# Weight loads of a mixture-of-experts block in pairs of 4 MB with rows of 32 KB, from the twelfth expert on

## The chip, the cores and the metric

The kernel runs on one core of a Trainium2 chip, alone. The metric is the device time of one execution in microseconds; "before" is the median of three runs. All data are fp32.

## The reference

One layer of a diffusion backbone over 256 latent tokens of width 1024, with 256 context tokens beside them: neighbourhood attention, then a mixture of experts in which each token goes to 4 of 32 experts.

```python
x = x + g1 * rms_norm(neighbourhood_attention(q, k, v, k_ctx, v_ctx, rpb) @ w_o, norm_g[1])
x = x + g2 * rms_norm(moe(modulate(rms_norm(x, norm_g[2]), sh2, sc2)), norm_g[3])

def clamped_swiglu_expert(xb, w_gu, b_gu, w_down, b_down):   # w_gu (1024, 2048), w_down (1024, 1024)
    gu = xb @ w_gu + b_gu
    gate = jnp.minimum(gu[..., :D_EXPERT], SWIGLU_LIMIT)
    up = jnp.clip(gu[..., D_EXPERT:], -SWIGLU_LIMIT, SWIGLU_LIMIT)
    return ((up + 1) * gate * jax.nn.sigmoid(gate * SWIGLU_ALPHA)) @ w_down + b_down
```

moe(): the router's logits, top 4, a softmax over them as gates; each token's output is the sum of its four experts' outputs by gate. Every expert's weights are used whatever the routing: 8 MB of w_gu and 4 MB of w_down each, 403 MB (decimal) over the 32.

## The kernel before

**Stages.** From 0 to about 250 us: the modulation vectors, projections, attention, the router. Then a loop over the 32 experts (`expert(e, ...)` on PE, numbered from 0 here), which takes the rest but for some 10 us at the end (combine, norm, store).

**Units.** An expert's weights come as six units of 2 MB, 16 KB in each of 128 partitions: units 0 to 3 are w_gu (256 of its rows each, two rows of 8 KB to a partition), units 4 and 5 are w_down (512 of its rows each, four rows of 4 KB to a partition). Unit u of expert e has the running number i = 6e + u, and unit number i is what "unit 154" means below. A unit's source is one contiguous piece of memory.

**Places.** There are 11 places of 16 KB per partition: six in the tensor `warena`, four in `parena`, one in `work`. Unit i goes to place `PLACE_AT[i % 11]`, an order that suits what earlier stages still hold in those tensors. So unit i comes into the place that unit i - 11 had.

**SP's queue** issues all weight loads, in order. For each unit (`load_expert`) it waits (1) that the unit that had the place has been used for the last time, in the last block of its expert (`wait_unit_used`, with the semaphores units_used, gu_ps and y_ps that PE raises), and (2) that the same unit of the expert before has landed, which keeps six units in flight. The last unit of all (191) is loaded in two halves, each with a semaphore of its own. Issues of the loop stand at L323 in the profile.

**PE's loop.** An expert's tokens are taken in blocks of 32; with the inputs at hand 32 experts have 47 blocks: expert 6 has five, 9 and 24 have three, 2, 7, 13, 17, 19, 20 and 21 have two, the others one. In each block, in this order: bias (L897), gate/up over eight chunks of 128 (L903, 16 matmuls a unit; PE waits for each unit's semaphore at its first chunk), combine of the block before (L851), gather of the next block's tokens (L837), the turn of the hidden vector (L927, L932), then the down product (L950), four chunks from unit 4, the turn of the gathered tokens (L844), and four chunks from unit 5. PE's matmuls work on four groups of 32 columns of the array at once (`PARTS`). In the last expert ten small matmuls on the identity (L913) follow each of the first three units.

```python
def landed(e, u):
    return 16 * (e + 1 + sum(1 for at, v in HALVED if v == u and at <= e))
...
if u < PLACES - UNITS:
    wait_unit_used(sp, u + 2 * UNITS - PLACES, before_last)
else:
    wait_unit_used(sp, u - (PLACES - UNITS), last)
sp.wait_ge(unit_in[u], landed(e - 1, u))
```

Of the kernel before, what the change touches and what calls it, by code (L numbers as in the profile page):

```python
# [21 lines left out]
P = 128  # L22
D = 1024
# [27 lines left out]
UNITS = 6  # L51
GU_UNITS = 4
PLACES = 11
PLACE_AT = (0, 1, 7, 8, 4, 5, 2, 3, 6, 9, 10)
UC = D // P
RING = 4
STEPS = 4 * KC // 2
# [4 lines left out]
def build(nc, x, c_cols, ctx, w_ada_first, w_ada, b_ada_cols, b_ada, norm_cols, norm_g, w_qkv, w_o, rpb,  # L62
          w_router, b_router, w_gu, b_gu, w_down, b_down, out):
    with ExitStack() as stack:
        def sb(name, shape, dt=F32):
            return stack.enter_context(nc.sbuf_tensor(name, shape, dt))
# [9 lines left out]


        with ExitStack() as first:
            w_lo_r, hT_hi_r, v_hi_r, hT_lo_r, _, k_hi_r = (
                first.enter_context(nc.sbuf_tensor(name, [P, words], F32R)) for name, words in  # L80
                (("w_lo_r", 16 * D), ("hT_hi_r", 4 * D), ("v_hi_r", 4 * D),
                 ("hT_lo_r", 4 * D), ("between_r", 4 * D), ("k_hi_r", 4 * D)))

        warena = sb("warena", [P, 24 * D])
        dn0 = 16 * D
        ada_pair = [[warena[:, (KC * h + 2 * i) * BANK:(KC * h + 2 * i + 2) * BANK] for i in range(KC // 2)]  # L90
# [52 lines left out]
        g2_row = sb("g2_row", [P, D])  # L143


        work = sb("work", [P, 7 * D])
        g1_row, sh2_row, a2_row = (work[:, i * D:(i + 1) * D] for i in range(3))
        ada_acc = work[:, 3 * D:4 * D]
        ada_rows = work[:, 3 * D:3 * D + BANK]
# [150 lines left out]

            return ap[:, h * BANK:(h + 1) * BANK].rearrange("p (q n) -> p q n", q=2)

        def unit_at(start, u):

            n = PLACE_AT[(start + u) % PLACES]
            for arena, places in ((warena, 6), (parena, 4), (work[:, 3 * D:], 1)):
                if n < places:
                    return arena[:, n * UNIT:(n + 1) * UNIT]
                n -= places

        x1_at = unit_at(E * UNITS, 0)[:, 0:TT * D].rearrange("p (t n) -> p t n", t=TT)

        def load_unit(sp, e, start, u):

            ex = bass.ds(e, 1)
            dst = unit_at(start, u)
            if u < GU_UNITS:
                src = w_gu[ex, 2 * u * P:2 * (u + 1) * P, :].rearrange("o (p c) n -> (o p) (c n)", c=2)
            else:
                half = u - GU_UNITS  # L320
                src = (w_down[ex, half * BANK:(half + 1) * BANK, :]
                       .rearrange("o (p c) n -> (o p) (c n)", c=4))
            sp.dma_start(dst, src).then_inc(unit_in[u], 16)  # L323

        def load_half(sp, e, start, u, c):

            if u < GU_UNITS:
                src = w_gu[e, 2 * u * P:2 * (u + 1) * P, :].rearrange("(p c) n -> p c n", c=2)[:, c, :]
            else:
                at = (u - GU_UNITS) * BANK  # L330
                src = (w_down[e, at:at + BANK, :]
                       .rearrange("(p c) n -> p c n", c=4)[:, 2 * c:2 * c + 2, :].rearrange("p c n -> p (c n)"))
            sp.dma_start(unit_at(start, u)[:, c * GU:(c + 1) * GU], src).then_inc(unit_in[u], 16)

        def landed(e, u):

            return 16 * (e + 1 + sum(1 for at, v in HALVED if v == u and at <= e))

        def wait_unit_used(sp, u, blocks):

            if u == GU_UNITS - 1:
                sp.wait_ge(gu_ps, blocks)
            elif u == UNITS - 1:
                sp.wait_ge(y_ps, blocks)
            else:

                sp.wait_ge(units_used, COUNTED * blocks + (u + 1 if u < GU_UNITS else u))
# [3 lines left out]
        def _(sp):  # L351
# [73 lines left out]
            sp.wait_ge(gates_ready, 1)  # L425
            load_half(sp, 1, UNITS, 4, 1)

            def load_expert(e, start, units):
                before_last = sp.value_load(first_block[0:1, bass.ds(e - 1, 1)], min_val=0, max_val=BLOCKS)
                last = sp.value_load(first_block[0:1, bass.ds(e, 1)], min_val=1, max_val=BLOCKS)  # L430
                for u in units:

                    if u < PLACES - UNITS:
                        wait_unit_used(sp, u + 2 * UNITS - PLACES, before_last)
                    else:
                        wait_unit_used(sp, u - (PLACES - UNITS), last)

                    sp.wait_ge(unit_in[u], landed(e - 1, u))
                    if (e, u) == (E - 1, UNITS - 1):
                        rows = w_down[e, BANK:2 * BANK, :].rearrange("(p c) n -> p c n", c=4)  # L440
                        for b in range(2):
                            sp.dma_start(unit_at(start, u)[:, b * GU:(b + 1) * GU],
                                         rows[:, 2 * b:2 * b + 2, :].rearrange("p c n -> p (c n)")
                                         ).then_inc(last_in[b], 16)
                    else:
                        load_unit(sp, e, start, u)

            sp.wait_ge(blocks_ready, 1)
            load_expert(1, UNITS, range(PLACES - UNITS, UNITS))
            for e in range(2, E):  # L450
                load_expert(e, UNITS * e % PLACES, range(UNITS))
            at = E * UNITS - PLACES
            last = sp.value_load(first_block[0:1, bass.ds(at // UNITS + 1, 1)], min_val=1, max_val=BLOCKS)
            wait_unit_used(sp, at % UNITS, last)
            sp.dma_start(x1_at, x1_kept.rearrange("(t p) n -> p t n", p=P)).then_inc(x1_back, 16)
# [90 lines left out]
        def _(pe):  # L546
# [282 lines left out]
            def part_rows(q):  # L829

                return slice(q * SLOTS, (q + 1) * SLOTS)

            def gather():

                for t in range(TT):
                    for q in range(PARTS):
                        mm = pe.matmul(xg_at[part_rows(q), :], sel[:, t, :],  # L837
                                       h2[:, t, q * PW:(q + 1) * PW], start=(t == 0), stop=(t == TT - 1))
                return mm

            def turn_gathered():
# [39 lines left out]

            def gate_and_up(rows, q):

                return rows.rearrange("p (b i j h c) -> p b i j h c", b=2, i=2, h=2, c=2)[:, :, q // 2, :, q % 2, :]

            next_end = pe.alloc_register("next_end")

            def expert(e, start, last=False):
# [4 lines left out]
                with pe.Fori(g_first, g_end) as g:  # L893
# [4 lines left out]
                    pe.wait_ge(xgT_sb, g + 1)  # L898
                    for k in range(KC):
                        if k % 2 == 0:  # L900
                            pe.wait_ge(unit_in[k // 2], landed(e, k // 2))
                        for q in range(PARTS):
                            mm = pe.matmul(gate_up[part_rows(q)], xgT[:, k % PC, k // PC, :],  # L903
                                           gate_and_up(unit[k // 2][:, k % 2 * GU:(k % 2 + 1) * GU], q),
                                           start=False, stop=(k == KC - 1))
                        if k % 2 == 1:
                            mm.then_inc(units_used if k < KC - 1 else gu_ps, 1)
                        if last and k % 2 == 1 and k < KC - 1:

# [27 lines left out]
                    for f in range(KC):  # L937
                        if f == KC // 2:

                            pe.wait_ge(xg_sb_ready, g + 3)  # L940
                            turn_gathered()
                        down = GU_UNITS + f // 4
                        if last and f >= 4:
                            if f % 2 == 0:
                                pe.wait_ge(last_in[f // 2 - 2], 16)
                        elif f % 4 == 0:
                            pe.wait_ge(unit_in[down], landed(e, down))
                        for q in range(PARTS):
                            c0 = (f % 4) * D + q * PW
                            mm = pe.matmul(y_at[part_rows(q), :], hidT[:, f % 2, f // 4 * 2 + f % 4 // 2, :],  # L950
                                           unit[down][:, c0:c0 + PW], start=(f == 0), stop=(f == KC - 1))
# [12 lines left out]
                    pe.reg_mov(this_first, this_end)  # L964
                    pe.reg_mov(this_end, next_end)
            for e in range(E):
                expert(e, UNITS * e % PLACES, last=(e == E - 1))
# [623 lines left out]
```

## Time and profile before

| | |
|---|---|
| median of 3 runs | 1193.46 us (1191.01 to 1194.05) |
| the profiled execution's own time | 1192.71 us |
| its span | 1190.2 us |
| PE busy | 988.3 us (83%) |
| DVE, ACT busy | 275.0 us, 251.9 us |
| DMA | 456.68 MB, mean 384 GB/s |
| granted TensorE clock, mean | 0.942 |

Busy time of PE is a sum over stages with different limits; it includes matmuls that are spread by waits. The span is what one execution took between its first and last instruction; the time of a run lies 2.5 us above it here. "SPq" is the queue of SyncE, which issues the loads. In the chain "DMA x<-y" is time for which the last-ending work waited for that transfer, counted from its issue. In a timeline "xN" merges N instructions, so a row's duration runs from the start of the first to the end of the last.

### The profile page before, as it was taken

Reading aid. Unit: us, or ns where it says so; the run is one execution under the profiler, and the core shown is the slowest. Engines: PE = TensorE matmul, PEld = TensorE weight load, DVE = VectorE, ACT = ScalarE, POOL = GpSimd, SP = SyncE. Lnnn points to the kernel's source line nnn. Section 1 sums busy time; section 2 is a strip of 40 time slices with the busy share of each in tenths; the row PEclk is TensorE's granted clock in tenths of the full one; section 3 lists DMA queues with packets and bytes.
Section 4 is the critical chain, followed back from the end, with each engine's and each line's share of the span. In section 5 each row is a group of like instructions: output and inputs, shape, how many; then the busy total and the mean of one; then the engine's idle time right before and its main releaser. Section 6 shows DMA issues by size and latency. Waiting matters only on the chain.

```text
span 1190.2 us, 23177 instructions
## 1 busy us (share of the span) xinstructions
PE 988.3 (83%) x9446; PEld 460.3 (39%) x9446; DVE 275.0 (23%) x703; ACT 251.9 (21%) x495; POOL 67.7 (6%) x96
## 2 busy tenths in 40 slices
PE   7999999989966799999857856777998779866666
PEld 5887754544421244444322322232443224322223
DVE  1488564251100011111100100010111011100002
ACT  2531264232211122222211211121222112211112
POOL 0122046310000000000000000000000000000000
PEclk9999999999988899999988988898999799988889
DMA  9996883899999955999999999999999999999996
GB/s 357 397 357 221 207 309 141 298 389 427 428 427 427 429 223 221 429 426 426 429 425 428 428 426 427 429 425 428 429 426 428 426 428 409 428 427 427 429 426 279
DMA packets 48059, 456.68 MB, mean 384 GB/s; under 512 B 6100, under 2 KB 8148, under 8 KB 22424
## 3 DMA queue, kind: packets, MB, share of 16 engines
q1 hardware_dynamic: 42824, 437.19, 88.7%
q0 software_dynamic: 5168, 18.48, 4.4%
q8 instruction: 55, 0.90, 0.3%
q14 instruction: 12, 0.10, 0.0%
HBM read 453.56 MB, written 2.10 MB: 383 GB/s over the span
## 4 chain that ended last, share of the span: by engine, by line
DMA 50%; PE 43%; DVE 3%; ACT 1%; issue 1%; SPq 1%; DVEq 0%; POOL 0%; ACTq 0%
DMA warena<-in_w_down 23%; DMA parena<-in_w_down 23%; PE psum L903 14%; PE psum L950 8%; PE psum L708 6%; DMA work<-in_w_down 2%; PE psum L594 2%; PE psum L851 2%; PE psum L837 2%; PE psum L680 1%; PE psum L725 1%; PE psum L796 1%; DMA warena<-in_w_ada_first 1%; PE psum L927 1%; PE psum L651 1%
## 5 line engine op out<-in xcount | busy, mean ns | idle before, releaser
L903 PE MATMUL psum<-warena,work 128*32 128x512 f32 x1712 | 232.9, 679 | 76.6 <-DMA warena<-in_w_gu 76.6
L903 PE MATMUL psum<-parena,work 128*32 128x512 f32 x1040 | 144.6, 685 | 48.5 <-DMA parena<-in_w_gu 48.5
L1490 DVE TENSOR_SCALAR work<-psum 128x256 f32<-128x256 f32 x47 | 20.0, 425 | 642.6 <-PE psum L903 642.6
L903 PEld LDWEIGHTS psum<-warena,work 128*32 128x32 f32 x1712 | 57.6, 115 | 231.8 <-issue 127.5
L1169 ACT ACTIVATE work<-work 128x256 f32<-128x256 f32 x47 | 19.6, 416 | 500.5 <-DVE work L1490 500.5
L950 PE MATMUL psum<-warena,work 128*32 128x256 f32 x1664 | 102.1, 382 | 17.3 <-DMA warena<-in_w_down 10.0
L903 PEld LDWEIGHTS psum<-parena,work 128*32 128x32 f32 x1040 | 34.9, 115 | 140.5 <-issue 93.0
L950 PE MATMUL psum<-parena,work 128*32 128x256 f32 x1152 | 71.7, 383 | 17.7 <-DMA parena<-in_w_down 12.3
L950 PEld LDWEIGHTS psum<-warena,work 128*32 128x32 f32 x1664 | 49.0, 109 | 55.2 <-ACT work L1171 12.5
L1169 ACT ACT_TABLE_LOAD x47 | 60.3, 1283 | 1.4 <-issue 0.5
L851 PE MATMUL psum<-work 32*128 32x256 f32 x768 | 57.1, 413 | 0.6 <-ACT work L1179 0.6
L851 PEld LDWEIGHTS psum<-work 32*128 32x128 f32 x768 | 36.0, 191 | 50.4 <-issue 49.0
L837 PE MATMUL psum<-h,work 128*32 128x256 f32 x768 | 51.5, 385 | 0.8 <-DVE work L1421 0.8
L950 PEld LDWEIGHTS psum<-parena,work 128*32 128x32 f32 x1152 | 34.0, 109 | 45.0 <-DMA parena<-in_w_down 14.1
L1421 DVE TENSOR_SCALAR work<-slot_no,pos 128x32 f32 (+1 forms) x96 | 18.7, 239 | 137.0 <-issue 137.0
L903 PE MATMUL psum<-work 128*32 128x512 f32 x256 | 36.9, 698 | 12.6 <-DMA work<-in_w_gu 12.6
L1179 ACT COPY work<-psum 128x256 f32<-128x256 f32 x47 | 17.5, 372 | 99.9 <-PE psum L950 99.9
L1176 ACT COPY work<-psum 128x256 f32<-128x256 f32 x47 | 17.5, 373 | 94.5 <-PE psum L844 94.5
L1171 ACT COPY work<-psum 128x256 f32<-128x256 f32 x47 | 17.5, 372 | 77.7 <-PE psum L927 77.7
L594 PE MATMUL psum<-parena,warena 128*128 128x256 f32 x128 | 29.5, 382 | 1.0 <-DVE parena L1221 1.0
L837 PEld LDWEIGHTS psum<-h,work 128*32 128x32 f32 x768 | 20.1, 109 | 25.3 <-issue 15.7
L1484 DVE TENSOR_SCALAR work<-slot_no,pos,gates 128x128 f32 x94 | 28.4, 344 | 0.6
(222 smaller groups left out, 1069.5 us busy)
## 6 DMA issues: line engine op xcount, KB each, us to landing
warena<-in_w_gu SPq DMA_DIRECT2D x66, 2048.0 KB, 29.3
parena<-in_w_gu SPq DMA_DIRECT2D x45, 2048.0 KB, 29.3
warena<-in_w_down SPq DMA_DIRECT2D x35, 2048.0 KB, 29.1
parena<-in_w_down SPq DMA_DIRECT2D x23, 2048.0 KB, 29.3
work<-in_w_gu SPq DMA_DIRECT2D x12, 2048.0 KB, 29.4
warena<-in_w_ada_first SPq DMA_DIRECT2D x16, 512.0 KB, 14.9
warena<-in_w_qkv SPq DMA_DIRECT2D x4, 2048.0 KB, 27.3
h<-in_w_ada POOLq DMA_DIRECT2D x16, 512.0 KB, 5.1
```

Source lines behind the costliest of these rows:

```text
L594: mm = pe.matmul(q_at(n), wq_sb[:, k, n * P:(n + 1) * P], hT[:, k, 0:SEQ], start=False, stop=(k == KC - 1), skip_group_check=True)
L708: mm = pe.matmul(psum[:, kv_bank(blk, j), :], lhsT, rhs, start=(k == 0 and i == 0), stop=(k == KC - 1 and i == 2))
L837: mm = pe.matmul(xg_at[part_rows(q), :], sel[:, t, :], h2[:, t, q * PW:(q + 1) * PW], start=(t == 0), stop=(t == TT - 1))
L851: mm = pe.matmul(moe_acc(t)[:, q, :], selT[part_rows(q), t * P:(t + 1) * P], y_sb[part_rows(q), :], start=False, stop=last, skip_group_che ...
L903: mm = pe.matmul(gate_up[part_rows(q)], xgT[:, k % PC, k // PC, :], gate_and_up(unit[k // 2][:, k % 2 * GU:(k % 2 + 1) * GU], q), start=Fa ...
L950: mm = pe.matmul(y_at[part_rows(q), :], hidT[:, f % 2, f // 4 * 2 + f % 4 // 2, :], unit[down][:, c0:c0 + PW], start=(f == 0), stop=(f == ...
L1169: act.activation(sig_sb, gate_sb, ACT.Sigmoid, scale=ALPHA).then_inc(sig_ready, 1)
L1171: act.copy(hidT, turned(hidT_at)).then_inc(hidT_sb, 1)
L1176: act.copy(xgT, turned(xgT_at)).then_inc(xgT_sb, 1)
L1421: ins = dve.tensor_scalar(sel[:, t, :], slot_no[:, bass.ds(j0 + 1, SLOTS)], pos[:, t, bass.ds(e, 1)], None, ALU.is_equal)
L1484: ins = dve.tensor_scalar(sel_gate[:, t], slot_no[:, bass.ds(j0 + 1, SLOTS)].unsqueeze(1) .to_broadcast([P, PARTS, SLOTS]), pos[:, t, bass ...
L1490: dve.tensor_scalar(gate_sb, psum[:, GATE_UP, 0:PW], LIMIT, None, ALU.min).then_inc(swiglu, 1)
```

## The change

From expert 11 on, two neighbouring units (0 and 1, 2 and 3, 4 and 5 of an expert) are loaded by one transfer of 4 MB with 32 KB in each partition, where their places are neighbours in memory. For this:

- the three tensors become views of one, `arena`, in the order `work`, `warena`, `parena`. The places are numbered in the order of memory, 0 to 10. Up to expert 10 units keep the places they had (`FIRST_PLACES`); from unit 66 on they take them in the order of memory (`LATER_PLACES`: 1 to 10, then 0).
- two units of a pair share 512 rows of w_gu, or all 1024 of w_down, such that a partition's 32 KB are contiguous in memory. This holds for all experts, so a unit that is loaded alone has rows of 16 KB that begin 32 KB apart.
- a pair raises the semaphore of its first unit, and PE waits for that one for both.
- a pair waits until both its places are free (`wait_places` takes the latest of the users before), and until the pair three before it has landed.
- unit pairs 190 and 191 (the last), and those whose first unit is in place 10, stay two loads.
- as rows of w_gu and w_down go to other partitions than before, the gather on PE reads the tokens' columns in another order, with steps, and the gate/up matmuls pick their columns with a wider step.

```diff
-PLACE_AT = (0, 1, 7, 8, 4, 5, 2, 3, 6, 9, 10)
+FIRST_PLACES = (1, 2, 8, 9, 5, 6, 3, 4, 7, 10, 0)
+LATER_PLACES = (1, 2, 3, 4, 5, 6, 7, 8, 9, 10, 0)
+PAIRED_FROM = 11
...
+        def place_of(i):
+            return (FIRST_PLACES if i < PAIRED_FROM * UNITS else LATER_PLACES)[i % PLACES]
+        def unit_at(start, u, units=1):
+            at = 3 * D + place_of(start + u) * UNIT
+            return arena[:, at:at + units * UNIT]
+        def paired(e, u):
+            i = UNITS * e + u - u % 2
+            return (e >= PAIRED_FROM and i + 2 < UNITS * E and place_of(i + 1) == place_of(i) + 1)
+        def landed_in(e, u):
+            return unit_in[u - u % 2 if paired(e, u) else u]
...
             if u < GU_UNITS:
-                src = w_gu[ex, 2 * u * P:2 * (u + 1) * P, :].rearrange("o (p c) n -> (o p) (c n)", c=2)
+                src = w_gu[ex, u // 2 * BANK:(u // 2 + 1) * BANK, :].rearrange("o (p b c) n -> (o p) b (c n)", b=2, c=2)
...
+        def load_pair(sp, e, start, u):
+            ex = bass.ds(e, 1)
+            if u < GU_UNITS:
+                src = w_gu[ex, u // 2 * BANK:(u // 2 + 1) * BANK, :].rearrange("o (p c) n -> (o p) (c n)", c=4)
+            else:
+                src = w_down[ex].rearrange("o (p c) n -> (o p) (c n)", c=8)
+            sp.dma_start(unit_at(start, u, 2), src).then_inc(unit_in[u], 16)
...
+        def loaded(e, u):
+            loads = sum(1 for before in range(e + 1) if u % 2 == 0 or not paired(before, u))
+            return 16 * (loads + sum(1 for before, v in HALVED if v == u and before <= e))
...
+            def wait_places(i, n, ends):
+                prev = max(max(j for j in range(i) if place_of(j) == place_of(i + k)) for k in range(n))
+                prev = max(prev, i + n - 1 - PLACES)
+                wait_unit_used(sp, prev % UNITS, ends[prev // UNITS])
...
+                    if paired(e, u):
+                        if u % 2 == 0:
+                            wait_places(start + u, 2, ends)
+                            sp.wait_ge(unit_in[u], loaded(e - 1, u))
+                            load_pair(sp, e, start, u)
+                        continue
+                    wait_places(start + u, 1, ends)
+                    sp.wait_ge(unit_in[u], loaded(e - 1, u))
...
-                        mm = pe.matmul(xg_at[part_rows(q), :], sel[:, t, :],
-                                       h2[:, t, q * PW:(q + 1) * PW], start=(t == 0), stop=(t == TT - 1))
+                        cols = h2[:, t, :].rearrange("p (i j h c) -> p i j h c", i=2, h=2, c=2)
+                        mm = pe.matmul(xg_at[part_rows(q), :].rearrange("p (j c) -> p j c", c=2), sel[:, t, :],
+                                       cols[:, q // 2, :, q % 2, :], start=(t == 0), stop=(t == TT - 1))
...
-                return rows.rearrange("p (b i j h c) -> p b i j h c", b=2, i=2, h=2, c=2)[:, :, q // 2, :, q % 2, :]
+                return rows.rearrange("p (b j q c) -> p b j q c", b=2, q=PARTS, c=2)[:, :, :, q, :]
...
-                            pe.wait_ge(unit_in[k // 2], landed(e, k // 2))
+                            pe.wait_ge(landed_in(e, k // 2), landed(e, k // 2))
```

## Rows read from the trace of the kernel before

**Rows 1.** The page, its slices of 29.75 us: DMA share, rate.

```profile
DMA  9996883899999955999999999999999999999996
GB/s 357 397 357 221 207 309 141 298 389 427 428 427 427 429 223 221 429 426 426 429 425 428 428 426 427 429 425 428 429 426 428 426 428 409 428 427 427 429 426 279
```

**Rows 2.** Waits of SP's queue: us in total, times, longest us.

```profile
SPq L323 <- PE psum L903: 156.7, 41, 48.4
```

**Rows 3.** The chain, 545 to 590: start us, us, what.

```profile
544.90 7.20 PE psum L903 x64
...
559.54 1.85 PE psum L903 x16
...
561.40 24.42 DMA warena<-in_w_down
```

**Rows 4.** PE's timeline, 540 to 596: start us, us, line, operation.

```profile
559.36 5.59 PE L903 MATMUL psum<-warena,work 128*32 128x512 f32 x48
...
569.72 1.93 PE L950 MATMUL psum<-parena,work 128*32 128x256 f32 x32 [0.24 <-ACT work L1171]
...
572.02 1.93 PE L950 MATMUL psum<-work 128*32 128x256 f32 x32
```

**Rows 5.** SP's queue, 556 to 576.

```profile
559.37 2.36 SPq L323 DMA_DIRECT2D warena<-in_w_down  x2
563.20 3.36 SPq L323 DMA_DIRECT2D warena<-in_w_gu  x2
```

**Rows 6.** The chain, 941 to 1119.

```profile
941.27 30.15 DMA warena<-in_w_down
...
1060.19 29.30 DMA parena<-in_w_down
1089.55 29.33 DMA parena<-in_w_down
```

**Rows 7.** SP's queue, two issues between 966 and 991.

```profile
966.74 0.33 SPq L323 DMA_DIRECT2D warena<-in_w_down  x1
...
990.65 0.33 SPq L323 DMA_DIRECT2D warena<-in_w_down  x1
```

**Rows 8.** PE's timeline in expert 24, 966 to 989.

```profile
966.82 1.93 PE L950 MATMUL psum<-warena,work 128*32 128x256 f32 x32 [1.24 <-DMA warena<-in_w_down]
...
972.33 1.50 PE L950 MATMUL psum<-warena,work 128*32 128x256 f32 x24 [0.22 <-issue]
...
988.61 1.99 PE L903 MATMUL psum<-warena,work 128*32 128x512 f32 x16
```

**Rows 9.** PE's timeline in the last expert.

```profile
1154.13 3.42 PE L903 MATMUL psum<-work 128*32 128x512 f32 x16 [2.46 <-DMA work<-in_w_gu]
...
1160.07 2.01 PE L903 MATMUL psum<-warena,work 128*32 128x512 f32 x16
...
1164.44 2.02 PE L903 MATMUL psum<-warena,work 128*32 128x512 f32 x16
...
1178.59 1.07 PE L950 MATMUL psum<-warena,work 128*32 128x256 f32 x16 [0.53 <-DMA warena<-in_w_down]
```

**Rows 10.** Stretches: us, busy time by engine, granted clock, DMA share, GB/s.

```profile
14.00:22.00 8.00, 6.24 (x86) 4.84 (x83) 0.87 (x3) 0.56 (x1) 0.00 (x0) 1.00 1.03 409
40.00:46.00 6.00, 6.00 (x66) 5.18 (x57) 2.74 (x8) 2.33 (x6) 0.00 (x0) 1.00 1.05 386
300.00:350.00 50.00, 40.67 (x446) 15.73 (x438) 8.24 (x27) 8.27 (x16) 0.00 (x0) 0.93 1.01 428
...
556.00:1178.00 622.00, 483.88 (x5036) 188.76 (x5028) 79.66 (x261) 96.23 (x175) 0.00 (x0) 0.91 1.00 426
```

**Rows 11.** Matmuls of L903 and L950: ns min/median/max.

```profile
L903 PE MATMUL psum<-warena,work x1712: 609/612/1063, 250.3 to 1165.8; 128*32 128x512 f32 x191
...
L950 PE MATMUL psum<-warena,work x1664: 376/379/404, 262.8 to 1179.3; 128*32 128x256 f32 x185
```

**Rows 12.** Loads issued at L323.

```profile
DMA to landing us min/median/max: 7.7/29.3/30.7
```

More of the change, by code:

```diff
@@ L78, in build @@
         with ExitStack() as first:
-            w_lo_r, hT_hi_r, v_hi_r, hT_lo_r, _, k_hi_r = (
+            _, w_lo_r, hT_hi_r, v_hi_r, hT_lo_r, _, k_hi_r = (
                 first.enter_context(nc.sbuf_tensor(name, [P, words], F32R)) for name, words in
-                (("w_lo_r", 16 * D), ("hT_hi_r", 4 * D), ("v_hi_r", 4 * D),
+                (("work_r", 7 * D), ("w_lo_r", 16 * D), ("hT_hi_r", 4 * D), ("v_hi_r", 4 * D),
                  ("hT_lo_r", 4 * D), ("between_r", 4 * D), ("k_hi_r", 4 * D)))
+        with ExitStack() as whole:
+            arena = whole.enter_context(nc.sbuf_tensor("arena", [P, 47 * D], F32))
+        work = sb("work", [P, 7 * D])
         warena = sb("warena", [P, 24 * D])
@@ L143, in build @@
         g2_row = sb("g2_row", [P, D])
-        work = sb("work", [P, 7 * D])
         g1_row, sh2_row, a2_row = (work[:, i * D:(i + 1) * D] for i in range(3))
@@ L301, in halved @@
             return ap[:, h * BANK:(h + 1) * BANK].rearrange("p (q n) -> p q n", q=2)
[L303 to L309, printed above, removed]
+        def place_of(i):
[8 more added lines that the diff above has]
+            return unit_in[u - u % 2 if paired(e, u) else u]
         x1_at = unit_at(E * UNITS, 0)[:, 0:TT * D].rearrange("p (t n) -> p t n", t=TT)
@@ L315, in load_unit @@
             ex = bass.ds(e, 1)
-            dst = unit_at(start, u)
             if u < GU_UNITS:
-                src = w_gu[ex, 2 * u * P:2 * (u + 1) * P, :].rearrange("o (p c) n -> (o p) (c n)", c=2)
+                src = w_gu[ex, u // 2 * BANK:(u // 2 + 1) * BANK, :].rearrange("o (p b c) n -> (o p) b (c n)", b=2, c=2)
             else:
-                half = u - GU_UNITS
-                src = (w_down[ex, half * BANK:(half + 1) * BANK, :]
-                       .rearrange("o (p c) n -> (o p) (c n)", c=4))
@@ L323, in load_unit @@
-            sp.dma_start(dst, src).then_inc(unit_in[u], 16)
+                src = w_down[ex].rearrange("o (p b c) n -> (o p) b (c n)", b=2, c=4)
+            sp.dma_start(unit_at(start, u), src[:, u % 2, :]).then_inc(unit_in[u], 16)
+        def load_pair(sp, e, start, u):
[5 more added lines that the diff above has]
+            sp.dma_start(unit_at(start, u, 2), src).then_inc(unit_in[u], 16)
@@ L325, in load_half @@
         def load_half(sp, e, start, u, c):
             if u < GU_UNITS:
-                src = w_gu[e, 2 * u * P:2 * (u + 1) * P, :].rearrange("(p c) n -> p c n", c=2)[:, c, :]
-            else:
-                at = (u - GU_UNITS) * BANK
-                src = (w_down[e, at:at + BANK, :]
-                       .rearrange("(p c) n -> p c n", c=4)[:, 2 * c:2 * c + 2, :].rearrange("p c n -> p (c n)"))
+                src = (w_gu[e, u // 2 * BANK:(u // 2 + 1) * BANK, :]
+                       .rearrange("(p b c) n -> p b c n", b=2, c=2)[:, u % 2, c, :])
+            else:
+                src = (w_down[e].rearrange("(p b c) n -> p b c n", b=2, c=4)[:, u % 2, 2 * c:2 * c + 2, :]
+                       .rearrange("p c n -> p (c n)"))
@@ L333, in load_half @@
             sp.dma_start(unit_at(start, u)[:, c * GU:(c + 1) * GU], src).then_inc(unit_in[u], 16)
+        def loaded(e, u):
+            loads = sum(1 for before in range(e + 1) if u % 2 == 0 or not paired(before, u))
+            return 16 * (loads + sum(1 for before, v in HALVED if v == u and before <= e))
         def landed(e, u):
-            return 16 * (e + 1 + sum(1 for at, v in HALVED if v == u and at <= e))
+            return loaded(e, u - u % 2 if paired(e, u) else u)
         def wait_unit_used(sp, u, blocks):
@@ L426, in _, with load_expert @@
             load_half(sp, 1, UNITS, 4, 1)
-            def load_expert(e, start, units):
-                before_last = sp.value_load(first_block[0:1, bass.ds(e - 1, 1)], min_val=0, max_val=BLOCKS)
-                last = sp.value_load(first_block[0:1, bass.ds(e, 1)], min_val=1, max_val=BLOCKS)
-                for u in units:
[L433 to L438, printed above, removed]
+            def wait_places(i, n, ends):
+                prev = max(max(j for j in range(i) if place_of(j) == place_of(i + k)) for k in range(n))
+                prev = max(prev, i + n - 1 - PLACES)
+                wait_unit_used(sp, prev % UNITS, ends[prev // UNITS])
+            def load_expert(e, units):
+                ends = {e - 2: sp.value_load(first_block[0:1, bass.ds(e - 1, 1)], min_val=0, max_val=BLOCKS),
+                        e - 1: sp.value_load(first_block[0:1, bass.ds(e, 1)], min_val=1, max_val=BLOCKS)}
+                start = UNITS * e
+                for u in units:
+                    if paired(e, u):
[6 more added lines that the diff above has]
+                    sp.wait_ge(unit_in[u], loaded(e - 1, u))
                     if (e, u) == (E - 1, UNITS - 1):
-                        rows = w_down[e, BANK:2 * BANK, :].rearrange("(p c) n -> p c n", c=4)
+                        rows = w_down[e].rearrange("(p b c) n -> p b c n", b=2, c=4)[:, 1]
                         for b in range(2):
@@ L448, in _ @@
             sp.wait_ge(blocks_ready, 1)
-            load_expert(1, UNITS, range(PLACES - UNITS, UNITS))
+            load_expert(1, range(PLACES - UNITS, UNITS))
             for e in range(2, E):
-                load_expert(e, UNITS * e % PLACES, range(UNITS))
+                load_expert(e, range(UNITS))
             at = E * UNITS - PLACES
+            assert place_of(at) == place_of(E * UNITS)
             last = sp.value_load(first_block[0:1, bass.ds(at // UNITS + 1, 1)], min_val=1, max_val=BLOCKS)
@@ L946, in expert @@
                         elif f % 4 == 0:
-                            pe.wait_ge(unit_in[down], landed(e, down))
+                            pe.wait_ge(landed_in(e, down), landed(e, down))
                         for q in range(PARTS):
                             c0 = (f % 4) * D + q * PW
-                            mm = pe.matmul(y_at[part_rows(q), :], hidT[:, f % 2, f // 4 * 2 + f % 4 // 2, :],
+                            mm = pe.matmul(y_at[part_rows(q), :], hidT[:, f % PC, f // PC, :],
                                            unit[down][:, c0:c0 + PW], start=(f == 0), stop=(f == KC - 1))
@@ L966, in _ @@
             for e in range(E):
-                expert(e, UNITS * e % PLACES, last=(e == E - 1))
+                expert(e, UNITS * e, last=(e == E - 1))
             total = pe.value_load(first_block[0:1, E:E + 1], min_val=1, max_val=BLOCKS)
```

## The prediction, made before the changed kernel was run

> **What bounds the kernel now.** I read the page's slices first [rows 1]. From the seventeenth slice (476 us) to the end the DMA engines are busy 9 tenths of every slice and move 425 to 430 GB/s, but for one slice at 409 and the last; in slices 15 and 16 they move half of that. So the expert loop is a stream of 2 MB units, and the end comes when the last unit has landed and PE has finished with it. The chain says the same: where experts have one block it consists of pieces "DMA ... in_w_down" of 29.3 us, each the wait for six units, and 1089.55 - 1060.19 = 29.36 from issue to issue is 4.89 us a unit [rows 6]. PE is behind only where an expert has several blocks of 32 tokens: a block is 14.64 us of PE work (544.90 to 559.54 in the chain [rows 3]) and an expert's six units are 29.4 us of transfer, so one or two blocks hide and three or more don't. Then loads wait for places: SP waits 156.7 us for PE's gate/up matmuls, 48.4 us of it at once [rows 2]. That one wait is slices 15 and 16; it lies ahead of the twelfth expert, where nothing is paired. To see what pairing does I then read SP's own issues and PE's timeline at the three places where a unit's turn to move and the freeing of its place are close: the change-over (expert 11 as counted from 0) [rows 3 to 5], expert 24, the one late expert with three blocks [rows 6 to 8], and the last expert [rows 9].
>
> **The gain: longer rows.** The rates of stretches with one row length each, engines full (share 1.00 to 1.05), are 386 GB/s at 2 KB rows, 409 at 4 KB and 428 at 16 KB [rows 10]. Per row on one of 16 engines: 2048 x 16 / 386 = 84.9 ns, 4096 x 16 / 409 = 160.2, 16384 x 16 / 428 = 612.5. The slopes are 75.3 and 75.4 ns per 2 KB, so a row costs 9.5 ns fixed plus 75.4 ns per 2 KB. A pair moves 8 rows of 32 KB on each engine where two units moved 16 of 16 KB: 8 x 9.5 = 0.076 us saved. Paired are, from unit 66 on, 63 aligned pairs less 5 whose first unit sits in place 10 (i = 86, 108, 130, 152, 174) less the last: 57. Gain 57 x 0.076 = **4.3 us**. From below it is 0, if a 32 KB row moves as two of 16 KB; from above 8.7 us, if all the fixed time of a pair went (16 x 9.5 ns x 57). The Trainium skill, "DMA: Bandwidth & Descriptors", section "Where 436 GB/s comes from", gives 16 ports x 32 B x 850 MHz = 435.2 GB/s as the ceiling; the trace's 428 is just under it, and at the ceiling the 57 pairs (239 MB) would gain an estimated 9 us, no more, which is the bound from above again.
>
> **Nothing for the first eleven experts' loads.** Rows stay 16 KB and now begin 32 KB apart. The 2 KB rows of w_qkv begin 12 KB apart and lie on one line with the 4 KB rows, so I price the pitch at zero. Issues: a pair takes one issue of 0.33 us for two, SP has time anyway. PE's reads: the gather, which read its 256 columns without gaps, now reads two words of every four, and gate/up, which read two of every four, reads two of every eight. The strided gate/up of before takes 612 ns for 512 columns, the contiguous down matmuls 379 for 256 [rows 11]: stride has cost nothing so far, and I price it at zero (rival below).
>
> **Cost 1: the change-over, 1.6 us.** Places go from the hand order to the order of memory, so pair (68, 69) takes the places of units 61 and 62, and waits for unit 62, the third of expert 10. Before, unit 68 had waited for unit 57 only. Expert 10's gate/up begins at 559.36 [rows 4]; its first use released an issue at 561.40 (end of the SP row 559.37 + 2.36 - 0.33), the second one at 563.20 [rows 5], so the third comes at 565.0. An idle queue needs 7.7 us from issue to landing [rows 12], 2.8 more than a unit's 4.9 in the stream. Unit 67 lands at 585.83 - 4 x 4.9 = 566.2 (585.82 is unit 71's landing, the end of the chain's piece [rows 3]). Late by 565.0 + 2.8 - 566.2 = 1.6 us. PE wants expert 11's third unit a block after expert 10's, at 559.36 + 3.6 + 14.64 = 577.6, and the pair lands at 577.5: PE is not late, the stream is, and it bounds all that follows. Bounds: 0 if landing overlaps more, 4.9 if it is a unit later.
>
> **Cost 2: expert 24, 4.3 us.** Pair (154, 155) waits for unit 144, the first of expert 24, which is used for the last time in its third block. Before, unit 154 had gone at 966.74 and only unit 155 waited, to 990.65 [rows 7], 2.04 us after that block's gate/up began at 988.61 [rows 8]. Unit 149 lands at 971.42 [rows 6], so unit 154 landed at 971.42 + 5 x 4.89 = 995.9 and the spare time was 995.9 - (990.65 + 2.8) = 2.4 us: no stall. Now the transfer must start a unit earlier (-4.9), and PE is later: in the first block the down matmuls had done their first half when unit 149 landed, and ended at 973.83; now all eight steps wait for the pair, and take 4.23 us from 971.46 (as from 569.72 to 572.02 + 1.93 in [rows 4]), that is 975.7, 1.87 later. Stall: 4.9 + 1.9 - 2.4 = 4.3 us, whatever was gained or lost ahead of it. The two-block experts (13, 17, 19, 20, 21) free their first place a block, 14.6 us, sooner, so their spare time of some 17 us shrinks to some 10 and covers it. Bounds: 2.5 (PE not later) and 5.7 (a unit's matmuls at the low clock after a longer idle; rival c).
>
> **Cost 3: the tail, 4.1 us.** The last pair (190, 191) is not paired, but the gate/up units are. Before, unit 186 let PE start at 1154.13, and from there it ran without a gap: each unit 2.0 us of matmuls and then its filler, 1164.44 - 1160.07 = 4.37 a unit, up to the down matmuls, which waited only 0.53 us for the last half unit [rows 9]. Now PE starts when unit 187 has landed: 1178.6 (the last half unit [rows 9]) - 4 x 4.9 = 1159.0, so 4.8 later. The whole PE chain shifts by 4.8, and uses the 0.53 that it had spare: 4.3; or, if the first unit runs at the full clock (2.0 instead of 3.42 us) and the second pair's landing at 1168.8 sets it, 3.85. I take 4.1. The combine and the final norm shift with it.
>
> **Sum.** 1.6 + 4.3 + 4.1 - 4.3 = +5.7 us. The profiled execution took 1192.71 us (span 1190.2 and 2.5 around it), so 1198.4; the median of the runs, 0.75 above it, gives **1199.2**. In the span: 1195.9.
>
> **Rivals.** (a) *Not slower: the stream gains far more.* If rows and transfers cost a fixed time beyond my line, the upper bound of 8.7 us applies; and the whole stretch 556 to 1178 runs at 426 GB/s where clean ones run at 428 [rows 10], 622 x 2 / 428 = 3 us of short delays that fewer rows may take away too. Then 10.0 - 8.7 - 3 = -1.7: 1191.8. It decides from a gain of 10 us on 57 x 9.79 = 558 us, a paired stretch at 436 GB/s. For it: rates rose with every step in row length; against it: each step by less, as the line has it. 12%. (b) *A 32 KB row is moved as two:* no gain, all costs: 1203.5. For it: no row over 16 KB is in this trace. 10%. (c) *The low clock.* PE now idles some 6 us between pairs, where it idled 3 us between units; after such an idle its first unit took 3.42 us instead of 2.0 [rows 9], and the granted clock of the paired stretch is 0.91 where the early ones have 1.00 [rows 10]. Of the two levels, 2.4 and 1.2 GHz, the lower in expert 24's first blocks and in the tail adds 3.42 - 2.0 = 1.4 us a unit, one or two units at each place: 1202 to 1205. 10%. (d) *The wider stride slows gate/up.* If 512 columns took twice as long, a block costs 7.2 us more in all 47; the twelve blocks of experts 6 (after its first) to 11, in which PE sets the pace, alone give 86 us: about 1280. The Trainium skill, "SBUF — State Buffer", in its note on 16-byte lines, asks for two reads per line, which two words of every eight still give; by that rule the sum stands as it is, and the trace has no row for this step yet. 5%. (e) *Within noise:* the costs are there and smaller by half (the clock high, PE not late at 24): about 1195. 13%. The forecast itself: 50%, 1197 to 1202.
>
> **Numbers.** A measurement of this kernel tells some 0.3% (3.6 us) from no change, so slower begins at 1197.0 and faster ends at 1189.9. Slower: b, c, d and the forecast but for its lower edge: 0.70. Same: e, that edge and most of a: 0.23. Faster: the rest of a, 0.07. The range leaves out d and the ends of a and c: 1191.5 to 1205.
>
> **What would show it.** Right: 57 issues of 4096 KB; pairs issued 9.7 us apart and rates of 431 to 432 GB/s in their stretches; a gap in the stream of 1.6 us just before 568 (unit 68) and of 4 to 5 us near 991 to 996, ahead of unit 154, its issue released by L903 (L940 or so after); down matmuls of one-block experts in one run of 4.2 us; PE's last gate/up 4.4 us closer to the end. Gate/up still 612 ns. Wrong: rates unchanged at 428 (b), over 435 (a), no gap at expert 24 because PE frees unit 144 sooner than I work out, matmuls of L903's successor over 650 ns (d), or a gap at a two-block expert.

## The result, and the profile after

The changed kernel takes 1204.33 us (median of 6 runs, 1203.79 to 1206.86) against 1192.53 us of before in the same rounds: ratio 1.0103, 95% interval 1.0089 to 1.0118. That is 11.8 us slower, where +5.7 was forecast. The profiled execution took 1204.22 us, its span 1202.5 us against 1190.2.

The page's slices (30 us each) and the rates of stretches of the kernel after:

```profile
DMA  9996884899999937998999999999999998999995
GB/s 357 397 355 220 195 307 185 300 394 425 427 429 427 427 142 294 418 428 358 426 431 429 437 426 432 432 431 428 432 426 435 428 388 348 432 428 428 432 431 227
```

```profile
300.00:350.00 50.00, 42.18 (x454) 15.90 (x447) 8.24 (x27) 8.26 (x16) 0.00 (x0) 0.93 1.01 429
...
566.00:572.00 6.00, 6.00 (x70) 2.14 (x60) 1.75 (x5) 0.42 (x1) 0.00 (x0) 1.00 0.51 175
...
988.00:996.00 8.00, 7.76 (x110) 3.74 (x106) 2.01 (x8) 2.83 (x6) 0.00 (x0) 1.00 0.21 88
...
1040.00:1160.00 120.00, 76.05 (x738) 28.54 (x734) 10.99 (x36) 13.59 (x25) 0.00 (x0) 0.84 1.00 430
```

The same stretches of the kernel before:

```profile
566.00:572.00 6.00, 5.76 (x78) 2.87 (x70) 2.12 (x7) 1.28 (x3) 0.00 (x0) 1.00 1.01 429
...
988.00:996.00 8.00, 8.00 (x84) 2.37 (x76) 0.00 (x0) 1.66 (x2) 0.00 (x0) 1.00 0.88 360
...
1040.00:1160.00 120.00, 77.84 (x700) 27.59 (x700) 10.99 (x36) 13.22 (x24) 0.00 (x0) 0.86 1.01 427
```

In a stretch the last three numbers are the granted TensorE clock, the DMA share and GB/s. Against [rows 1] two new dips stand in the paired part, at the 19th slice (358) and at the 33rd and 34th (388, 348). The stretches show why: the DMA engines are idle for half of 566 to 572, and for four fifths of 988 to 996, the two places of costs 1 and 2. In the kernel before they were busy all through the first, and idle for about 1 us of the second. In the clean stretch from 1040 the rate is 430 GB/s where it was 427.

The chain of the kernel after, three parts (start us, us, what); against [rows 3, 6]:

```profile
547.35 7.33 PE psum L940 x62
...
562.39 5.55 PE psum L940 x46
567.94 0.02 issue
567.95 0.33 SPq L344
...
568.46 22.67 DMA arena<-in_w_down
```

```profile
944.24 29.14 DMA arena<-in_w_down
973.38 0.14 issue
973.52 3.59 PE psum L987 x32
977.11 0.43 PE psum L881 x2
977.55 1.86 PE psum L987 x32
979.41 0.46 PE psum L934 x4
979.87 7.33 PE psum L940 x64
...
994.90 5.55 PE psum L940 x47
```

```profile
1102.92 33.99 DMA arena<-in_w_gu
...
1136.98 29.07 DMA arena<-in_w_gu
1166.05 0.14 issue
1166.19 3.64 PE psum L940 x16
```

A piece "DMA" that ends gives the landing of its last unit, and so the shift of the stream can be read at three points, and the end of the span is a fourth. Unit 71 lands at 568.46 + 22.67 = 591.13, before at 585.83; unit 149 at 973.38, before 971.42; unit 181 at 1102.92 + 33.99 = 1136.9, before at 1118.9 + 2 x 4.9 = 1128.7.

| | before | after | shift | what lies between |
|---|---|---|---|---|
| unit 71 lands | 585.8 | 591.1 | +5.3 | longer blocks on PE, and the change-over |
| unit 149 lands | 971.4 | 973.4 | +2.0 | 36 pairs: -3.3 |
| unit 181 lands | 1128.7 | 1136.9 | +8.2 | expert 24, less the gain of 14 pairs |
| end of the span | 1190.2 | 1202.5 | +12.3 | the tail |

Each column is one execution, so a shift is good to about 1 us: between the landings of units 71 and 149 the kernel before took 385.6 us, and the three kernels without pairs that are shown below took 384.6 to 385.0.

SP's queue of the kernel after: pairs go out at L344, units alone at L335; last the pairs' times from issue to landing:

```profile
996.80 0.33 SPq L344 DMA_DIRECT2D arena<-in_w_down  x1
```

```profile
DMA to landing us min/median/max: 12.3/29.1/34.0
```

Pair (154, 155) is issued at 996.80, long after its turn; before, unit 155 had gone at 990.65 [rows 7]. PE's timeline in the last expert, against [rows 9]:

```profile
1166.19 3.64 PE L940 MATMUL psum<-arena,work 128*32 128x512 f32 x16 [5.02 <-DMA arena<-in_w_gu]
...
1173.00 2.04 PE L940 MATMUL psum<-arena,work 128*32 128x512 f32 x16
...
1190.04 1.93 PE L987 MATMUL psum<-arena,work 128*32 128x256 f32 x32
```

From 1166.19 PE runs to 1191.97 with no gap but the 0.24 us for ScalarE that it had before too; the wait of 0.53 us for the last half unit is gone, since PE is now later than the weights. Matmuls by line (ns min/median/max), the kernel after; then the bias matmuls of the kernel before (its L897):

```profile
L940 PE MATMUL psum<-arena,work x3008: 618/620/1063, 249.5 to 1183.2; 128*32 128x512 f32 x188
...
L934 PE MATMUL psum<-bgu,pick x188: 613/614/621, 249.1 to 1160.5; 96*32 96x512 bf16 x188
```

```profile
L897 PE MATMUL psum<-bgu,pick x188: 390/392/396, 250.1 to 1151.3; 96*32 96x512 bf16 x188
```

Gate/up went from 612 to 620 ns, as good as forecast; the four bias matmuls ahead of it, which the prediction had not looked at, from 392 to 614. In the chain a block is 562.39 - 547.35 = 15.04 us, before 14.64: 0.40 more, of which the bias row, 0.46 us after and 0.23 before, is 0.23. Ten such blocks lie between the second block of expert 6 and expert 10. The chain at the first of them, after and then before:

```profile
412.00 7.34 PE psum L940 x64
```

```profile
413.04 7.29 PE psum L903 x60
```

From there to expert 10's gate/up it is 562.39 - 412.00 = 150.39 us, before 559.54 - 413.04 = 146.50: 3.9 us more, less the 1.0 by which the run of blocks had begun sooner in this execution.

### The profile page after: what moved, and what is told of

Read it like the earlier page. It is cut to its first block, busy times and chain, and to the rows that moved or that the text cites. A ratio compares the mean times of both kernels' runs of the same rounds, so it can differ in the third digit from the quotient of the medians.

```text
span 1202.5 us, 23043 instructions
## 1 busy us (share of the span) xinstructions
PE 1006.3 (84%) x9446; PEld 466.6 (39%) x9446; DVE 275.0 (23%) x703; ACT 251.7 (21%) x495; POOL 67.5 (6%) x96
## 2 busy tenths in 40 slices
DMA packets 39850, 456.67 MB, mean 380 GB/s; under 512 B 5188, under 2 KB 7236, under 8 KB 21512
## 4 chain that ended last, share of the span: by engine, by line
DMA 52%; PE 42%; DVE 3%; issue 1%; ACT 1%; SPq 1%; DVEq 0%; POOL 0%; ACTq 0%
DMA arena<-in_w_down 36%; DMA arena<-in_w_gu 14%; PE psum L940 13%; PE psum L987 8%; PE psum L744 6%; PE psum L630 2%; PE psum L888 2%; PE psum L874 2%; PE psum L716 1%; PE psum L761 1%; DMA warena<-in_w_ada_first 1%; PE psum L832 1%; PE psum L687 1%; PE psum L934 1%; PE psum L881 1%
## 5 line engine op out<-in xcount | busy, mean ns | idle before, releaser
L940 PE MATMUL psum<-arena,work 128*32 128x512 f32 x3008 | 407.7, 692 | 132.1 <-DMA arena<-in_w_gu 132.1
L940 PEld LDWEIGHTS psum<-arena,work 128*32 128x32 f32 x3008 | 103.1, 119 | 413.4 <-issue 306.4
L987 PE MATMUL psum<-arena,work 128*32 128x256 f32 x3008 | 191.0, 396 | 37.2 <-DMA arena<-in_w_down 28.9
L987 PEld LDWEIGHTS psum<-arena,work 128*32 128x32 f32 x3008 | 93.2, 113 | 105.4 <-issue 33.5
L934 PE MATMUL psum<-bgu,pick 96*32 96x512 bf16 x188 | 29.8, 614 | 0.0
L1211 ACT COPY work<-psum 128x512 f32<-128x512 f32 x47 | 27.8, 592 | 0.0
L744 PE MATMUL psum<-v_hi_r,hT_hi_r 128*128 128x512 f32 x64 | 26.0, 406 | 0.0
L744 PE MATMUL psum<-hT_hi_r,k_hi_r 128*128 128x512 f32 x64 | 25.9, 405 | 0.0
L630 PEld LDWEIGHTS psum<-parena,warena 128*128 128x128 f32 x128 | 23.5, 190 | 4.9 <-DVE parena L1258 1.3
```

The lines of the kernel that those rows point to most:

```text
L630: mm = pe.matmul(q_at(n), wq_sb[:, k, n * P:(n + 1) * P], hT[:, k, 0:SEQ], start=False, stop=(k == KC - 1), skip_group_check=True)
L744: mm = pe.matmul(psum[:, kv_bank(blk, j), :], lhsT, rhs, start=(k == 0 and i == 0), stop=(k == KC - 1 and i == 2))
L934: pe.matmul(gate_up[part_rows(q)], pick[:], gate_and_up(bgu3, q), start=True, stop=False)
L987: mm = pe.matmul(y_at[part_rows(q), :], hidT[:, f % PC, f // PC, :], unit[down][:, c0:c0 + PW], start=(f == 0), stop=(f == KC - 1))
L1211: act.copy(xg_selT, xg_selT_at).then_inc(xg_sb_ready, 1)
```

## The experiments

All times are medians. They come from three batches, each with its own timing of before: 1193.24 us beside layout_only, bias_packed, tail_single and stall_single; 1192.2 beside order_only, layout_packed, down24_single and all_fixed; 1192.66 beside the last two. So a difference of times from different batches is good to 1 or 2 us. Against the changed kernel, for instance, bias_packed, tail_single, stall_single and down24_single gain 4.1, 4.6, 7.4 and 2.7 us by their medians, and 5.5, 6.0, 9.3 and 2.1 by their ratios to before.

| kernel | us | ratio to before, interval | share of the change |
|---|---|---|---|
| the change itself | 1204.33 | 1.0103 (1.0089 to 1.0118) | all |
| layout_only | 1194.76 | 1.0010 (1.0001 to 1.0020) | rows and columns, old places, no pairs |
| layout_packed | 1193.51 | 1.0009 (1.0000 to 1.0019) | the same, bias read without gaps |
| order_only | 1196.46 | 1.0039 (1.0025 to 1.0053) | layout and new places, no pairs |
| bias_packed | 1200.25 | 1.0057 (1.0043 to 1.0070) | all, bias read without gaps |
| tail_single | 1199.75 | 1.0053 (1.0039 to 1.0066) | all, last expert's gate/up alone |
| stall_single | 1196.9 | 1.0025 (1.0011 to 1.0040) | all, (68, 69) and (154, 155) alone |
| down24_single | 1201.67 | 1.0085 (1.0071 to 1.0099) | all, (148, 149) alone |
| all_fixed | 1191.15 | 0.9990 (0.9980 to 0.9999) | packed bias, five pairs alone |
| all_fixed_again | 1190.5 | 0.9976 (0.9967 to 0.9985) | the same |
| gentle_order | 1189.7 | 0.9975 (0.9959 to 0.9991) | and another order of places |

**layout_only.**

```diff
-PAIRED_FROM = 11
+PAIRED_FROM = E
```

> The new order of rows and of columns in all loads and matmuls, but no pair and no new order of places. Theory A (the loss comes from the pairs: two stalls of the stream of 4.1 and 6.5 us and a tail of 4.1 us, less 4.3 us of gain; the wider steps only make a PE block 0.4 us longer, which counts where PE sets the pace): the stream keeps its places and its spare time, so within 1.5 us of before, 1192.5 to 1194. Theory B (rows that begin 32 KB apart, or the matmuls' wider steps, carry the loss): 1199 or more, with a rate under 427 GB/s in the stretches or a stall at the multi-block experts.

1194.76 us: theory A. The layout that the pairs need costs 1.5 us in itself (0.1 to 2.4 by the interval), so most of the loss comes with pairs and places.

**bias_packed.** The bias is kept as (q, j, c) instead of (j, q, c), so each matmul reads 512 neighbouring columns.

```diff
-            part_of(pool.tensor_copy(bgu3, bgu_raw))
+            part_of(pool.tensor_copy(by_quarter(bgu3), by_column(bgu_raw)))
...
-                        pe.matmul(gate_up[part_rows(q)], pick[:], gate_and_up(bgu3, q), start=True, stop=False)
+                        pe.matmul(gate_up[part_rows(q)], pick[:],
+                                  bgu3[:, q * BANK:(q + 1) * BANK].rearrange("p (b j c) -> p b j c", b=2, c=2),
+                                  start=True, stop=False)
```

> The changed kernel, but the bias of gate/up is kept in SBUF in the order in which its matmuls read it, so they read without gaps. Theory A: the four bias matmuls take 0.24 us again instead of 0.44, PE reaches expert 10 some 2.4 us sooner, and the stall at the change-over falls from 4.1 to about 1.7; at expert 24 it falls by 0.4 from 6.5. Together 2.5 to 3 us under the changed kernel, 1201.5. Theory B (the longer block comes from gate/up and the gather): the block stays at 15.0 us and the time at 1204.3.

1200.25 us, 4.1 under the changed kernel, more than expected. The bias matmuls' row, of this kernel:

```profile
L940 PE MATMUL psum<-bgu,pick x188: 381/381/527, 249.4 to 1157.5; 96*32 96x512 bf16 x188
```

614 ns fall to 381 by the order in SBUF alone, the same type, shape and count. In its trace unit 71 lands at 588.8, 2.4 us sooner than in the changed kernel, as worked out. The rest lies at expert 24, where the down matmuls had the full clock in this kernel (see below): unit 181 lands 4.7 us sooner. The span ends only 3.0 us sooner, so 1.7 of it was lost again behind that, and the trace bears out the expected size rather than the median's 4.1.

**layout_packed.** Both edits above.

> The new layout in all loads with the old order of places, no pairs, and the packed bias. Theory A: the PE block is 14.8 us instead of 15.04; with twelve blocks ahead of expert 12 where PE sets the pace PE is 2.9 us sooner, and as the stream has little spare time there, 1 to 2 us under the layout alone: 1193 to 1194. Rival: the stream covers it, 1194.8.

1193.51 us, 1.3 under layout_only, but before was 1.0 lower in this batch too. The ratios are 1.0009 and 1.0010: that the packed bias helps without pairs is not shown.

**tail_single.**

```diff
-            return (e >= PAIRED_FROM and i + 2 < UNITS * E and place_of(i + 1) == place_of(i) + 1)
+            return (e >= PAIRED_FROM and i not in (186, 188) and i + 2 < UNITS * E and place_of(i + 1) == place_of(i) + 1)
```

> The changed kernel, but the four gate/up units of the last expert are loaded alone. Theory A: the end follows the last landing by 1.1 us of down matmuls again instead of 5.2; two pairs' gain of 0.15 is given up: 3.9 us under the changed kernel, 1200.4. Theory C (the tail is long because PE's clock falls in its longer idle before the last expert): less than 2 us is won, since unit 186 still finds PE after an idle.

1199.75 us, 4.6 under the changed kernel. PE's timeline at its end:

```profile
1160.16 2.04 PE L940 MATMUL psum<-arena,work 128*32 128x512 f32 x16 [0.20 <-DMA arena<-in_w_gu]
...
1176.30 2.04 PE L940 MATMUL psum<-arena,work 128*32 128x512 f32 x16 [0.43 <-DMA arena<-in_w_gu]
...
1186.15 1.07 PE L987 MATMUL psum<-arena,work 128*32 128x256 f32 x16 [0.54 <-DMA arena<-in_w_down]
```

PE waits for every unit again, and 0.54 us for the last half, as before [rows 9]. Theory C is out. From the landing of unit 179 to the end of the span it is 1202.5 - 1127.2 = 75.3 us in the changed kernel, 1197.7 - 1126.0 = 71.7 here and 1190.2 - 1118.9 = 71.3 before, so 3.6 of the 4.0 us came back with the pairs unmade.

**stall_single**, with `i not in (68, 154)` in the same line.

> The changed kernel, but units 68 and 69 and units 154 and 155 are loaded alone. Theory A: unit 68 waits for unit 61 instead of 62, one use (1.8 us) sooner, so the first stall falls from 4.1 to about 1.9; unit 154 goes early again and unit 155 alone waits for expert 24's third block, which gives the stream one unit (4.9 us): the stall falls from 6.5 to about 1.7, not to 0, since PE is still some 4 us later there than before (down pair awaited whole, at the low clock) and the spare time was 2.4. Together 6.8 us under the changed kernel: 1197.5. Theory D (the gap at expert 24 is the transfer's own, not its wait for a place): no change there, 1202 to 1204.

1196.9 us, 7.4 under the changed kernel, so theory D is out. At expert 24 hardly any stall is left: unit 154 goes at 974.62, its turn, and unit 155 at 996.31, and the stretch 988 to 996 has a DMA share of 0.85 (360 GB/s) where the changed kernel had 0.21 and before 0.88. Units 149 and 181 land 157.1 us apart, in the changed kernel 163.5 and before 157.3; thirteen pairs should have taken 1.0 off the last, so some 0.8 us of stall stays. I had expected 1.7, counting on the low clock; here the down matmuls had the full clock, as it had been low before them, in 966 to 969 (0.55). SP's queue (the second of the two issues ends the row) and the stretch:

```profile
974.62 22.02 SPq L335 DMA_DIRECT2D arena<-in_w_down  x2
```

```profile
988.00:996.00 8.00, 7.76 (x106) 3.70 (x102) 1.68 (x7) 2.89 (x5) 0.00 (x0) 1.00 0.85 360
```

At the change-over unit 68 is issued at 568.95, 3.7 us after expert 10's gate/up began, where the pair's issue came 5.6 after it: one use sooner, as worked out. But PE came to expert 10 2.8 us later in this execution than in the changed kernel's, and unit 71 lands at 592.4, no sooner. The trace doesn't show what the edit gives at this place, then; by expert 24 alone it gives 6.4 us.

**down24_single**, with `i not in (148,)`.

> The changed kernel, but the two down units of expert 24, 148 and 149, are loaded alone; the pair (154, 155) that stalls stays. Theory A: PE's down matmuls do their first half while unit 149 is still coming, so PE is not late by the 1.9 us of a half, nor by the 1.7 us of the low clock after a long idle: the stall at expert 24 falls from 6.5 to some 3 us, 3.4 us under the changed kernel, 1200.9. Rival G (PE's lateness is not what the pair waits for, only its early turn is): the stall stays at 4.9 or more and the time at 1203 to 1204.

1201.67 us, 2.7 under the changed kernel, where A had 3.4. The two ratios' intervals overlap (1.0071 to 1.0099 and 1.0089 to 1.0118), so the times alone don't settle it; the traces do. Pair (154, 155) is issued at 993.97, 2.8 us sooner than in the changed kernel, so G is out: the pair did wait for a late PE. Its PE does the down matmuls of expert 24's first block in two parts again:

```profile
972.34 1.93 PE L987 MATMUL psum<-arena,work 128*32 128x256 f32 x32 [0.24 <-ACT work L1208]
974.64 1.93 PE L987 MATMUL psum<-arena,work 128*32 128x256 f32 x32
```

**order_only**, with `return False` for that line.

> The changed kernel's layout and its new order of places from unit 66 on, but no pairs at all. Theory A: unit 68 waits for unit 61 of expert 10 and stalls the stream by 1.3 to 2 us, since the place order alone brings the wait to expert 10; no stall at expert 24, tail as before: 1.5 us over the new layout alone, 1196.3. Rival F (the change-over's stall comes from the pair alone): 1194.8, as the layout alone.

1196.46 us as forecast, 1.7 over layout_only, which was timed in another batch; the ratios to before, 1.0039 and 1.0010, have intervals that don't meet. The change-over costs something by the order of places alone, so F is out: in its trace the DMA share from 562 to 566 is 0.64, where before had 0.98.

**all_fixed.** The packed bias, and `i not in (68, 148, 154, 186, 188)`.

> The changed kernel with the packed bias, and with units 68 and 69, 148 and 149, 154 and 155 and the last expert's four gate/up units loaded alone; 52 pairs are left. Theory A: no stall at expert 24 (its down units land and are used one by one, so PE is not late, and the spare time of 2.4 us covers the block's 0.15 us), at most 1 us at the change-over, the tail of before; gain 52 x 0.075 = 3.9 us. That is 2.9 to 3.9 us under the new layout alone with packed bias (some 1193 to 1194): 1190, just under before. Rival E (the gain of the longer rows is given back elsewhere in the stream, by longer short delays): as before, 1193 or more.

1191.15 us, ratio 0.9990: under before by 1 us, where 1190 was expected. Rival E is out too: against layout_packed of the same batch the 52 pairs win 2.4 us, and the two intervals (0.9980 to 0.9999 and 1.0000 to 1.0019) don't meet. In its trace the issue of unit 68 still waits, at 564.19, for PE.

**gentle_order** and **all_fixed_again**, on one chip.

```diff
-LATER_PLACES = (1, 2, 3, 4, 5, 6, 7, 8, 9, 10, 0)
+LATER_PLACES = (1, 2, 5, 6, 7, 8, 9, 10, 3, 4, 0)
```

> As all_fixed, but from unit 66 on the places go in the order 1, 2, 5, 6, 7, 8, 9, 10, 3, 4, 0, so that units 68 and 69 wait for units 59 and 60 and not for 61 and 62; 42 pairs are left. Theory A: the stall of 2.4 us that all_fixed still had at unit 68 goes, ten pairs' gain of 0.75 us is given up: 1.7 us under all_fixed and some 3 us under before, 1189.5. Rival (the 2.4 us are covered anyway by spare time further on): 0.7 us over all_fixed.

> The same kernel as all_fixed, on the same chip as gentle_order, for the difference of the two: 1191.2, within 0.1% under before; a stall of about 2 us at unit 68 in its trace again. Rival: that stall was an accident of one execution and is not there now.

1189.7 and 1190.5 us. Both are faster than before in this batch by a quarter of a per cent, with intervals below 1; which of the two is better isn't settled (0.9975 and 0.9976), and the forecast of 1.7 us between them isn't borne out. The same kernel, all_fixed, was 0.9990 in the batch before, so its gain is 0.1 to 0.25%. The wait at unit 68 is in its second trace again (issue at 565.39), so it was no accident of one execution. SP's queue at unit 68, of all_fixed and then of gentle_order:

```profile
564.19 2.16 SPq L335 DMA_DIRECT2D arena<-in_w_gu  x2
```

```profile
560.21 2.38 SPq L335 DMA_DIRECT2D arena<-in_w_gu  x2
```

The issue comes 4 us sooner with the other order, and the stall is nearly gone: the DMA share from 562 to 566 is 0.89 where all_fixed had 0.76, and unit 71 lands at 586.6, in all_fixed at 588.7. Why so little of these 2 us is left at the end isn't shown; the ten missing pairs account for 0.8.

## Why the prediction was right, and where its sizes were off

The direction, the three places and the waits there were right; the sum was 6 us too low, half of what came. 1204.33 lies in the stated range, near its top, and above the forecast's own 1197 to 1202. It lies in the band that rival c had for the low clock, but that clock accounts for 1.7 of the 6 us; most of the rest is a term that the prediction had at nothing and that no rival named, PE's longer blocks. So the range held the time in part by luck. By its steps:

- **The gain, 4.3 us.** Right. From unit 71 to 149 the changed kernel, bias_packed, tail_single and stall_single, all with 36 pairs there, take 382.0 to 382.3 us; layout_only, layout_packed and order_only, with the same layout and no pair, 384.6 to 385.0. That is 2.3 to 3.0 us, 0.06 to 0.08 a pair, where 0.076 was worked out (3.3 us against before). The rate is 430 GB/s where 431 to 432 was named. A 32 KB row does move as one: the page counts 39850 packets, before 48059; the 8209 less are 57 pairs x 128 rows and 16 small packets (under 512 B) for each transfer that went. Rivals a and b are out. The ceiling of 435.2 GB/s in the Trainium skill ("DMA: Bandwidth & Descriptors", section "Where 436 GB/s comes from") stands: stretches of 110 us and more show 430.
- **Rows 32 KB apart cost nothing.** Right: 429 GB/s in 300 to 350.
- **"Stride has cost nothing so far, and I price it at zero."** This step failed. For gate/up's fp32 it held (612 to 620 ns). The bias matmuls read bf16 by the same function, and the prediction did not list them: 392 to 614 ns, and 381 packed. With 8 ns more a matmul elsewhere a block takes 0.40 us longer. PE sets the pace from expert 6 to 11, so its lateness adds up there: 3.9 us over ten blocks. It comes without any pair: in layout_only, too, unit 71 landed at 589.7, 3.9 us after before's. (That all data are fp32 holds for the inputs; the kernel keeps this bias as three bf16 parts.)
- **Cost 1, 1.6 us.** The mechanism was right, the term too small: the issue at 567.95, not 565.0, and the stream 5.3 us behind at unit 71. The 2.95 us of the issue are the longer blocks. What the rest is, beyond 1.6 + 2.95, isn't shown. Of the 5.3 us the engines' idle time between 562 and 572 is 3.8 (shares 0.78 in the first 4 us and 0.51 in the other 6), so 1.5 had come before it.
- **Cost 2, 4.3 us.** Mechanism right (stall_single, down24_single), the term too small: the shift of 6.2 us is what 14 pairs' gain of 1.1 left of a stall of some 7. The third block's gate/up began 994.70 - 973.38 = 21.3 us after unit 149's landing, 19.06 by my sum and 17.19 before. 1.7 of the difference are the down matmuls at the lower of the clock's two levels: 3.59 us for 32 of them where tail_single took 1.93 (rival c). The rest, 0.6, is about the longer block, twice. So PE's delay is 2.3 us more than worked out, and that is most of what the term lacked. In 973.50 to 977.10 the granted clock was 0.53 in the changed kernel and 1.00 in tail_single:

```profile
973.50:977.10 3.60, 3.58 (x33) 1.62 (x33) 0.99 (x4) 0.00 (x0) 0.00 (x0) 0.53 0.99 428
```

```profile
973.50:977.10 3.60, 2.83 (x46) 1.80 (x50) 0.99 (x4) 0.37 (x1) 0.00 (x0) 1.00 1.01 437
```

- **Cost 3, 4.1 us.** The sum was right: 12.3 - 8.2 = 4.1 us. Its parts missed by some 0.9 us each way: PE's start moved 12.06 us, 3.9 beyond the stream's 8.2 and not 4.8, and its first unit and filler took 3.64 and 3.31 us at the lower clock where before they took 3.42 and 2.66.
- **Rival d**, a gate/up twice as slow, didn't come; its small relative did, at the bias. Rival e is out.

Added up at the places, the shifts read above, +5.3, -3.3, +6.2 and +4.1, make the span's +12.3. Why the low clock meets expert 24's down matmuls in one kernel and not in the others is open. It is low for some microseconds in each of them: the granted clock of 966 to 972 is 0.94 in the changed kernel, 0.75 in tail_single and 0.78 in stall_single, where it falls on gate/up matmuls behind which PE waits for the down pair anyway.

## What to carry to other kernels

Merging transfers that are already large wins only the fixed time per row, here 0.08 us of 9.8 a pair; its price is that a buffer is asked for one transfer earlier and a consumer starts one transfer later, and both have to be set against the spare time at the few places where consumer and stream are close. In this kernel it paid, by 0.1 to 0.25%, once five critical pairs were left apart and the bias was packed. Merge where the spare time is long, and keep single transfers at the tail, behind consumers that take several passes, and where buffers change their order. When a layout changes, list every instruction that reads through the changed access pattern, by type, not the costliest alone.

## What the runs showed of the hardware that I had not expected

A bf16 moving operand of 512 columns took 381 ns read without gaps, 392 with two of every four elements and 614 with two of every eight; fp32 took 612 with two of four and 620 with two of eight. The Trainium skill, "SBUF — State Buffer", says in its note on 16-byte lines that two reads per line are enough for full rate. Two of eight bf16 are two per line, and here that is not full rate; for fp32, two per line with every other line left out, it nearly is. The measurement decides.
